# A two-layer hybrid decoder trunk on eight cores: another way to load the first block of x, and other orders of work in the fill and the drain

**Trace summary.** The page is one execution under the profiler, slowest core; times in us unless marked ns, Lnnn a source line. Parts: engine busy times, 40 slices in busy tenths (PEclk is TensorE's granted clock), DMA queues, the critical chain, the costliest instruction groups (busy, mean ns, idle before and its releaser), DMA issues.

```text
span 3198.7 us, 66234 instructions; the slowest of 8 cores (3184.6 to 3198.7 us)
## 1 busy us (share of the span) xinstructions
PE 3026.1 (95%) x19008; PEld 1594.9 (50%) x19008; DVE 2366.6 (74%) x4452; ACT 2119.1 (66%) x4128; POOL 564.7 (18%) x682
## 2 busy tenths in 40 slices
PE   5769788999999999999999999999999999999897
PEld 2445444555555555555555555555555555555443
DVE  4777576777777777777777777777777777777565
ACT  4666565677676767676777767777676767777533
POOL 4333221111111111111111111111111111111121
PEclk8889999999999999999999999999999999999999
DMA  9688777697988978797887969788786878777663
GB/s 275 200 263 258 243 238 235 177 223 201 236 209 213 229 210 207 206 217 213 220 223 210 230 188 226 201 222 219 205 236 201 219 204 215 207 219 196 190 206 118
DMA packets 523232, 688.08 MB, mean 215 GB/s; under 512 B 261504, under 2 KB 277888, under 8 KB 522880
## 3 DMA queue, kind: packets, MB, share of 16 engines
q1 hardware_dynamic: 506192, 667.06, 74.2%
q0 software_dynamic: 16688, 16.78, 4.4%
HBM read 548.43 MB, written 94.37 MB: 201 GB/s over the span
## 4 chain that ended last, share of the span: by engine, by line
PE 82%; DVE 6%; ACT 4%; issue 4%; DMA 3%; POOL 1%; SPq 1%; DVEq 0%; ACTq 0%; POOLq 0%
PE pbA L459 13%; PE pbC L459 13%; PE pbD L459 12%; PE pbB L459 12%; PE pbB L593 5%; PE pbA L593 5%; PE pbC L593 5%; PE pbD L593 4%; PE pbE L578 2%; PE pbD L469 2%; PE pbB L469 2%; PE pbC L469 2%; PE pbA L469 1%; PE pbG L546 1%; PE pbG L529 1%
## 5 line engine op out<-in xcount | busy, mean ns | idle before, releaser
L1185 POOL TENSOR_TENSOR lnmv<-lnmv,mhalf 128x1 f32<-128x1 f32 x118 | 183.3, 1554 | 1482.1 <-DVE lnmv L1087 1482.1
L789 ACT ACTIVATE E<-pbF,nmx 128x256 f32<-128x256 f32 x256 | 118.8, 469 | 248.8 <-DVE nmx L1058 248.5
L459 PE MATMUL pbC<-xTb,wp 128*128 128x512 bf16 x1152 | 273.5, 380 | 0.5 <-DMA wp<-winB 0.5
L459 PE MATMUL pbA<-xTb,wp 128*128 128x512 bf16 x1152 | 273.8, 381 | 0.0
L459 PE MATMUL pbB<-xTb,wp 128*128 128x512 bf16 x1152 | 272.1, 379 | 1.1 <-POOL wp L1226 1.1
L459 PE MATMUL pbD<-xTb,wp 128*128 128x512 bf16 x1152 | 272.1, 379 | 0.5 <-ACT KT L706 0.5
L459 PE MATMUL pbA<-xTa,wp 128*128 128x512 bf16 x920 | 225.6, 389 | 35.1 <-DMA xTa<-xt 24.9
L459 PE MATMUL pbC<-xTa,wp 128*128 128x512 bf16 x904 | 220.0, 387 | 4.2 <-ACT zab L837 2.3
L1205 POOL TENSOR_TENSOR sgcv<-zab,sgcv 128x512 f32<-128x512 f32 x128 | 162.9, 1273 | 317.2 <-ACT sgcv L842 317.2
L801 ACT ACTIVATE P<-E,rden 128x256 bf16<-128x256 f32 x512 | 218.2, 500 | 0.1
L459 PE MATMUL pbB<-xTa,wp 128*128 128x512 bf16 x880 | 213.6, 387 | 4.2 <-ACT zab L837 2.3
(11 more groups left out here) (234 smaller groups left out, 6624.9 us busy)
## 6 DMA issues: line engine op xcount, KB each, us to landing
wp<-winB SPq DMA_DIRECT2D x1044, 256.0 KB, 4.9
wo<-woutB SPq DMA_DIRECT2D x116, 768.0 KB, 7.9
xres<-x SPq DMA_DIRECT2D x128, 512.0 KB, 6.2
x<-xres SPq DMA_DIRECT2D x64, 512.0 KB, 6.7
y<-xres SPq DMA_DIRECT2D x64, 512.0 KB, 4.6
xTb<-w_in SPq DMA_DIRECT2D x37, 512.0 KB, 9.9
winB<-wp SPq DMA_DIRECT2D x72, 256.0 KB, 8.9
xTa<-xt POOLq DMA_DIRECT2D x15, 1024.0 KB, 17.7
```

Source lines behind the costliest of these rows:

```text
L459: mm = T.matmul(p[:], lhsT=wp[:, kc, :], rhs=xT[:, kc, :], start=(kc == 0), stop=(kc == 7))
L789: op = A.activation(out=k.E[:, tt, :], in_=k.psum(*name)[:, tt % 2 * 256:(tt % 2 + 1) * 256], func=AF.Exp, bias=k.nmx[:, tt:tt + 1], accum ...
L1185: P.tensor_tensor(out=mv[:, 2:3], in0=mv[:, 1:2], in1=k.mhalf[:], op=ALU.pow).then_inc(S["lnrstd"], 1)
```

**Starting point.**

- time, median of 3: 3206.33 us (3196.3 to 3549.35)
- profiled execution: 3199.79 us, span of the slowest core 3198.7 us
- TensorE busy: 3026.1 us (95%)
- VectorE / ScalarE / GpSimd busy: 74% / 66% / 18%
- chain that ended last, by engine: PE 82%, DVE 6%, ACT 4%, issue 4%, DMA 3%
- first 80 us: DMA engines 90% busy or more, 275 GB/s
- TensorE busy, 0 to 300 us / 300 to 600 us: 206.8 us / 259.6 us
- TensorE busy, 3000 to 3140 us: 122.8 us

**Computes.**

```python
DN_ALPHA = (2 * DEPTH) ** 0.25          # DEPTH = 2, D_MODEL = 1024, SEQ = 2048, BATCH = 32

def reference(x, mem, w_in, w_out, ln_g, ln_b, hgrn_lb_logits, hgrn_norm_w, conv_w,
              mem_ln_g, mem_ln_b, w_mem_kv):
    kv = layer_norm(mem, mem_ln_g, mem_ln_b) @ w_mem_kv      # 256 memory tokens per sequence
    mem_k, mem_v = ...                                       # 4 heads of 128
    lb_all = ...
    for layer in range(DEPTH):
        z = x @ w_in[layer]                                  # (B,S,4608)
        za, zb, zc, zg, zx = jnp.split(z, [1024, 2048, 3072, 4096], axis=-1)
        if layer % 2 == 0:
            mix = hgrn2_mixer(za, zb, zc, zg, lb_all[0], hgrn_norm_w[0])   # gated linear recurrence, 8 heads
        else:
            mix = short_conv_mixer(za, zb, zc, zg, conv_w[0])  # za * conv3(zb * zc) * silu(zg)
        xa = mem_cross_attn(zx, mem_k, mem_v)                # softmax over 256 memory tokens
        y = jnp.concatenate([mix, xa], axis=-1) @ w_out[layer]
        x = layer_norm(DN_ALPHA * x + y, ln_g[layer], ln_b[layer])
    return x
```

**Modification.** The first block of x is no longer cast in its transfer: eight float32 pieces (128 x 512) go by SyncE's queue, behind the first staged weights, into tiles that step 0 doesn't use yet; VectorE casts the even pieces and ScalarE the odd ones. In steps 0 to 9 TensorE does the state product behind the value projection, and the memory projections ahead of the unit's output product. In short steps ScalarE's norm of the unit comes behind the convolution and the attention probabilities, and VectorE's output of the unit behind the convolution's product. In the drain TensorE does all four parts of the convolution ahead of the output tile, two of them ahead of the attention scores.

```diff
@@ -65,7 +65,7 @@
     ["full_" + b for b in BANKS] + ["drained_" + b for b in BANKS]
     + ["consts", "eps", "mhalf", "ident", "fresh", "zero", "params", "affine", "lng0", "lng1", "lbl", "lbp", "convw", "normw", "lbsig"]
     + ["mem_in0", "mem_in1", "mstat", "mvar", "mlog", "mrstd", "mneg", "mnorm", "mscale", "mtb", "ktok", "xtb0", "xtb1"]
-    + [f"stage{i}" for i in range(9)] + ["recast", "bounce0", "bounce1", "wo_back0", "wo_back1"] + [f"x_first{c}" for c in range(4)]
+    + [f"stage{i}" for i in range(9)] + ["recast", "bounce0", "bounce1", "wo_back0", "wo_back1"] + [f"x_raw{c}" for c in range(8)] + ["x_first0", "x_first1"]
     + [f"{n}{i}" for n in ("part", "back") for i in range(NPARTS)] + [f"wo_load{i}" for i in range(4)]
     + [f"{n}{i}" for n in ("x_res", "stored") for i in range(NRES)] + ["x_in0", "x_in1"]
     + ["lf", "en", "ed", "dgx", "rs", "rsg", "sq", "scan", "rho", "dsub", "carry", "dgd", "rho0", "ktb", "qtb", "ub", "state",
@@ -421,6 +421,8 @@
     k.E = k.sb(es, "E", [128, 4, 256], F32)
     k.P = k.sb(es, "P", [128, 4, 256], BF16)
     k.PT = k.sb(es, "PT", [128, 4, 2, 128], BF16)
+
+    k.xraw = [t[:] for t in (k.thf, k.qf, k.lf, k.Dt, k.En, k.gf[0], k.gf[1])] + [k.E[:, 2:4, :].rearrange("p a m -> p (a m)")]
     k.bank = {b: k.ps(es, "pb" + b, [128, ST], F32) for b in BANKS}
 
 
@@ -453,9 +455,9 @@
         p, full = open_bank(None, *projection(k, part))
         wp = weights(part)
         for kc in range(8):
-            if part == (0, 0, 1) and kc % 2 == 0:
-
-                pe.wait_ge(S[f"x_first{kc // 2}"], 16)
+            if part == (0, 0, 1):
+
+                pe.wait_ge(S[f"x_first{kc % 2}"], kc // 2 + 1)
             mm = T.matmul(p[:], lhsT=wp[:, kc, :], rhs=xT[:, kc, :], start=(kc == 0), stop=(kc == 7))
         mm.then_inc(full, 1)
 
@@ -601,6 +603,22 @@
         for kc in range(8):
             mm = T.transpose(out=pb[:, kc, :], in_=k.xbb[tt % 2][:, kc * 128:(kc + 1) * 128], identity=k.ident[:])
         mm.then_inc(full, 1)
+
+    def conv_part(v, a):
+        if v % 8 == 0 and a == 0:
+            if v // 8 < ROWS_BY_DMA:
+                pe.wait_ge(*k.drained("yt", v // 8, 3))
+            else:
+                for i in range(2):
+                    pe.wait_ge(S[f"xtb{i}"], 16 * 2 * (v // 8 + 1 - ROWS_BY_DMA))
+        project((1, v, a), k.xTb[v // 8 % 2])
+
+    def memory_projections(s):
+        for part in k.memory_parts(s):
+            if part[0] == "k":
+                memory_keys(part)
+            else:
+                memory_values(part)
 
     for s in range(k.nsteps):
         it, j = divmod(s, 8)
@@ -622,12 +640,14 @@
             unit_scores(u - 1)
         if unit:
             project((0, u, 3), xT)
-        if ends:
+        if ends and s >= 10:
             unit_state(u - 1)
         if k.rows_by_pe(s):
             transposes(*k.rows_by_pe(s))
         if unit:
             project_rows((0, u, 2), xT)
+        if ends and s < 10:
+            unit_state(u - 1)
         if k.memory_read(s - 1) and s <= PROBS_BY_DMA:
             read_transposes(*k.memory_read(s - 1))
         if s == 0:
@@ -637,35 +657,36 @@
         if read:
             l, sb, h = read
             project((l, 8 * sb + h, 4), k.xTb[sb % 2] if l else xT)
-        if tile:
+        if not unit and conv:
+
+            conv_part(v, 0)
+            conv_part(v, 1)
+        if tile and unit:
             out_half(*tile, 0)
         if read:
             read_scores(*read)
-        if tile:
+        if tile and unit:
             out_half(*tile, 1)
+        if s < 10:
+            memory_projections(s)
         if ends:
             unit_out(u - 1)
-        for part in k.memory_parts(s):
-            if part[0] == "k":
-                memory_keys(part)
-            else:
-                memory_values(part)
-        if conv:
-            if v % 8 == 0:
-                if v // 8 < ROWS_BY_DMA:
-                    pe.wait_ge(*k.drained("yt", v // 8, 3))
-                else:
-                    for i in range(2):
-                        pe.wait_ge(S[f"xtb{i}"], 16 * 2 * (v // 8 + 1 - ROWS_BY_DMA))
-            project((1, v, 0), k.xTb[v // 8 % 2])
+        if s >= 10:
+            memory_projections(s)
+        if unit and conv:
+            conv_part(v, 0)
         if k.memory_read(s - 1):
             read_values(*k.memory_read(s - 1))
         if ends and not k.is_short(s):
             unit_square_sums(u - 1)
+        if unit and conv:
+            conv_part(v, 1)
         if conv:
-            project((1, v, 1), k.xTb[v // 8 % 2])
-            project((1, v, 2), k.xTb[v // 8 % 2])
-            project((1, v, 3), k.xTb[v // 8 % 2])
+            conv_part(v, 2)
+            conv_part(v, 3)
+        if tile and not unit:
+            out_half(*tile, 0)
+            out_half(*tile, 1)
 
 
 
@@ -673,6 +694,9 @@
 
 def scalar_program(k, act):
     A, S = k.nc.scalar, k.sem
+    for kc in range(1, 8, 2):
+        act.wait_ge(S[f"x_raw{kc}"], 16)
+        A.copy(out=k.xTa[0][:, kc, :], in_=k.xraw[kc]).then_inc(S["x_first1"], 1)
     act.wait_ge(S["lbl"], 16 + 1)
     A.activation(out=k.lbp[:, 0, :], in_=k.lbl[:, 1, :], func=AF.Sigmoid).then_inc(S["lbsig"], 1)
 
@@ -891,12 +915,14 @@
             conv_a(v)
         if k.memory_read(s - 1):
             read_out(*k.memory_read(s - 1))
-        if k.has_unit(u - 1):
+        if k.has_unit(u - 1) and not k.is_short(s):
             unit_rms(u - 1)
         if k.has_unit(v):
             conv_b(v)
         if read:
             read_probs(*read)
+        if k.has_unit(u - 1) and k.is_short(s):
+            unit_rms(u - 1)
         if tile and tile[0] == 0:
             row_cast(*tile)
 
@@ -906,6 +932,9 @@
 
 def vector_program(k, dve):
     V, S = k.nc.vector, k.sem
+    for kc in range(0, 8, 2):
+        dve.wait_ge(S[f"x_raw{kc}"], 16)
+        V.tensor_copy(k.xTa[0][:, kc, :], k.xraw[kc]).then_inc(S["x_first0"], 1)
     onesb = k.ones[:, 0:1].to_broadcast([128, ST])
 
     dve.wait_ge(S["lbl"], 16)
@@ -1156,12 +1185,14 @@
             read_reciprocal(*read)
         if tile:
             normalise(*tile)
-        if k.has_unit(u - 1):
+        if k.has_unit(u - 1) and not k.is_short(s):
             unit_out(u - 1)
         if k.memory_rows(s):
             memory_stats(k.memory_rows(s))
         if k.has_unit(v):
             conv_product(v)
+        if k.has_unit(u - 1) and k.is_short(s):
+            unit_out(u - 1)
 
 
 
@@ -1225,8 +1256,6 @@
                     pool.wait_ge(*k.written_back(old))
         P.tensor_copy(out, k.stage[k.stage_of[f]]).then_inc(S["recast"], 1)
 
-    for c in range(4):
-        P.dma_start(out=k.xTa[0][:, 2 * c:2 * c + 2, :], in_=k.xt_d[2 * c:2 * c + 2, :, 0:ST].rearrange("k p t -> p k t")).then_inc(S[f"x_first{c}"], 16)
     P.memset(k.lneps[:], LN_EPS).then_inc(S["eps"], 1)
     P.memset(k.mhalf[:], -0.5).then_inc(S["mhalf"], 1)
     first = k.unit_casts(0)
@@ -1385,6 +1414,8 @@
         Y.dma_start(out=k.mlb, in_=k.mb_d[0:1, :].partition_broadcast(128)).then_inc(S["affine"], 16)
 
     stage((0, 0, 1))
+    for kc in range(8):
+        Y.dma_start(out=k.xraw[kc], in_=k.xt_d[kc, :, 0:ST]).then_inc(S[f"x_raw{kc}"], 16)
     Y.dma_start(out=k.lbl[:], in_=k.lbl_d[:, :, :]).then_inc(S["lbl"], 16)
     with k.nc.allow_non_contiguous_dma(reason="one column"):
         Y.dma_start(out=k.normw[:], in_=k.nw_d[:, :]).then_inc(S["normw"], 16)
```

**After the run.** Run time went up by 2.1%.

The changed kernel is slower: 1.021 times the kernel before (95% interval 1.0169 to 1.0248). That it is slower is clear of the noise; whether by more or by less than 2% is not. Its times were 3267, 3271 and 3281 us; a fourth execution, of 3579 us, ran at a lower granted clock, as some executions of every kernel here did on the cores of one die or both, and these are left out of all ratios and comparisons. Its profiled execution took 3266.71 us against 3199.79 us, with a span of 3265.6 us on the slowest core. The busy digits and the granted clock of the two pages show where: it is the last slices that changed (40 slices; each digit is tenths).

The account below looks back on a forecast made before the run. The prediction took TensorE to bound the kernel, so that only its waits count: 3200 us, less 28 us at the start, plus 40 us net in the drain, gave 3212 us, range 3175 to 3250, no change by 2%.

Parts of the forecast that it names:

- 28 us won in the fill: Start and early steps: 10 us kept from the earlier first projection plus 18 us from the new orders, 28 us gained.
- 40 us lost in the drain: Drain: ten new TensorE waits, 56 us, less some 16 us of old waits hidden, a net loss of 40 us.
- a TensorE wait of 5.6 us: Drain: next step's first fill waits for the bank VectorE's product frees behind the output tile, ten steps, 56 us.
- 16 us of old waits: Drain: waits such as the 6.2 us for output weights are hidden in return, some 16 us.
- The early start of x: Start: first projection runs about 13 instead of 27.8 us; other weights come behind x, so 10 of 15 us kept.
- New orders in the short steps: Steps 1 to 9 and 14 to 17: value projection ahead of state product, and other orders, together gain 18 us.
- The strongest case for slower: Early steps stay transfer-bound, gaining nothing; drain's new wait 2 us longer in six steps, hiding none: 3268 us; slower 0.05.

**Why the prediction was wrong.**

The forecast was no change by 2%, 3212 us (3175 to 3250): 28 us won in the fill, the first steps in which the engines still wait for their data, and 40 us lost in the drain, the last steps, which have no unit. Measured was 1.021 times the kernel before, 3271 us, with the profiled execution 67 us longer. The fill came near its forecast; the size of the drain's loss was wrong.

- **Main cause.** In the drain TensorE does the output tile as the last work of each step. VectorE and ScalarE have other work queued behind that tile's residual and norm, and TensorE needs that work to begin the next step, so the engines run one after the other instead of side by side. The drain, from ScalarE's start on the last unit to the end, went from 257 to 345 us by the medians of the eight cores. With only TensorE's drain order put back it took 255 us, and the kernel took 0.9948 times the kernel before (0.9931 to 0.9966), 17 us less.
- **The drain: the step that failed.** The prediction counted a TensorE wait of 5.6 us, for the bank that VectorE's convolution product frees, in each of ten steps: 56 us. It took off 16 us of old waits that would be hidden: "Net loss 40 us". Both terms came near what was measured. There were 56.8 us of such waits, though as nine of 6.3 us (part of the agreement is luck), and the old waits for the convolution's output, the output weights and the attention queries fell by 17.4 us, from 21.4 to 4.0 (10.0 + 6.2 + 5.2 to 3.8 + 0.2). But the drain grew by 88 us, because the sum took the wait for one bank as the whole price. Three terms stood at nothing. First the clock: at full clock eight 128x512 matmuls take 1.89 us, after a wait of 6.2 us they took 3.46 at a granted clock of 0.51, and TensorE's busy time in the drain grew by 20.1 us for the same matmuls, some 2 us behind each of ten long waits. Then a wait of 14.8 us, in place of the tenth wait for the product, for the next block's rows, which are cast and transferred only after the norm of the tile, and now had no convolution's work in front of them. Then ten microseconds of short waits for ScalarE's copies (2.8 + 1.7 + 1.6 + 1.4 + 1.3 + 1.3), since the attention's exponentials stand ahead of them. These terms make 56.8 - 17.4 + 20.1 + 14.8 + 10.1 = 84.4 of the 88 us; a wait of 3.9 us for the last unit's squares is most of the rest.
- **The mechanism was too narrow as well.** The prediction named one bank, the convolution's third part, held on VectorE. Work was then moved ahead of the tile step by step, in kernels whose transposing transfers were plain copies; with the changed order their drain took 346 us, with the old one 255. With the product moved ahead on VectorE it fell only to 334 us: the bank of the fourth part was held just as long by ScalarE, behind the cast of the tile's rows, and seven waits of 42 us took the place of nine of 57. With both banks freed early it fell to 312, and with the attention's reciprocal and the convolution's copies ahead of the tile too, to 286. So 60 of the 91 us are work queued behind the tile or, for the copies, behind the attention's exponentials, shown by moving it. The last 31 us are shown only by their rows: against the changed kernel with only TensorE's old drain order, TensorE was idle some 22 us longer (56.0 and 34.3 us, medians of the cores), of which 15 are the wait for the rows, and busy some 6 us longer for the same matmuls (228.3 and 221.9). No run took this part away by itself.
- **The early start of x.** The prediction said that 10 us of 15 would be kept, because the other weights then come behind x. In the changed kernel the last matmul on the first block of x began 12 us earlier (15.5 instead of 27.9 us), but the next projection then waited 4.5 us for its weights. With the pieces of x alone ScalarE started on unit 23, the end of the fill, 7 us earlier. A part was given back, as said; about 3 us less than forecast was kept, no more than the cores of a run differ.
- **New orders in the short steps.** The prediction took 18 us for them; the kernel with the whole change but TensorE's drain order reached unit 23 16 us before the kernel with the pieces of x alone. The wait for the transposed keys fell from 24.3 to 5.0 us in the first 320 us. The fill's gain in all, by the medians of the eight cores, is 25 us against the predicted 28.
- **The strongest case for slower**, 3268 us, came near to the measured time by luck: it had the fill gaining nothing and the waits of the drain 2 us longer in six steps; the fill kept its gain, and the drain lost more than that case gave it.

That waits cost twice is also what the Trainium skill says, in "TensorE: Matmul & The Clock Gate", section "HAM oscillation — how this bites in real kernels": work that stalls between bursts falls back to the lower clock and starts each burst cold. The trace agrees: the granted clock was 1.00 ahead of a 6.2 us wait and 0.51 behind it.

**What to carry to other kernels.**

Before an engine's work is moved to the end of a step, list for every other engine what stands behind the consumer of that work in its own program, and which banks, buffers or transfers that work releases; each of them can become a wait of the next step. A wait row names only the last releaser: with that one gone the next one held TensorE nearly as long (57 us became 42, and the drain fell by 12 us), so a row's total is not what its removal will bring. Where TensorE waits some 6 us, add the slow matmuls behind the wait to the price (20 us of busy time beside 68 us of idle here).

**What the runs showed of the hardware.**

After each of the nine waits of 6.0 to 7.7 us in the changed kernel's drain, the first eight 128x512 matmuls took 3.4 to 3.6 us, against 1.89 in a running stretch; the granted clock of one such burst was 0.51 and was 1.00 again directly behind it. With four casting transfers of GpSimd's queue the last part of x landed at 27.8 us (23.9 us in the chain); with eight plain float32 pieces on SyncE's queue the first cast began at 7.18 us and the last matmul on x at 15.48 us. The casts themselves took 0.43 us each on VectorE and 0.62 us on ScalarE.
